# Second layer's attentions: biases scaled ahead on ScalarE, scores and maximum from one VectorE instruction

## Chip, core and metric

The program runs on one core of one Trainium2 chip. The metric is the device time of one execution in microseconds; of several executions the median is given. A profile is one execution, recorded instruction by instruction.

## What is computed

Two blocks in a row on 256 tokens of width 1024, all in 32-bit floats. The first block has two layers. Its second layer is what the change touches: it projects the normalised input to queries, keys and values of two attentions, called c and d in the kernel, of eight heads of 64 each:

```python
qc = _rmsnorm(_split_heads(q_c, N_HEADS), c_qnorm_g[i])
o_c = _nsa_attention(qc, ...)       # three branches: compressed, selected, window
qd = _rmsnorm(_split_heads(q_d, N_HEADS), d_qnorm_g[i])
o_d = _banded_attention(qd, kd, vd, slopes, SWA_WINDOW, d_sinks[i])
y = concatenate([o_c * silu(z_c), o_d * silu(z_d)])
x = x + y @ w_out[layer]
```

In each attention a score is the product of a normalised query and a key, divided by 8, minus a slope times the distance (a linear bias), masked, and goes through a softmax; d has a sink in the denominator. `_rmsnorm` divides by the root of the mean square, which is one number for each query and head. The second block (retention, dilated attention, a feed-forward part of width 4096) follows and is not touched.

## The kernel before, in words

All five engines run a program of their own, written out by hand, each in one fixed order; semaphores alone tie them together. TensorE's products are made from a high and a low part of each operand (three products for one), 256 columns at a time. A weight unit of 128x2048 is loaded by DMA (queue SP), its high part made by ScalarE (L1421, in `passing`, called ahead of whatever ScalarE waits for next) or for a few units by GpSimd (L673), and its low part by GpSimd (L683). TensorE takes the units in the order of a plan.

The attentions are cut into units (`attention_units`, L266): one unit is four heads of one block of 128 queries (qt 0 or 1) against its keys, 128 for qt 0, 256 for qt 1. Part c has two groups of heads x two query blocks = four steps, each with three units: branch 1 (selected), branch 2 (window), branch 0 (compressed, 15 keys). Part d has four steps of one unit. So the stage has 16 units; they are numbered from 0 here, 0 to 11 for c, 12 to 15 for d. qt alternates by step.

A unit goes through the engines like this:

- TensorE `scores(u)` (L936): four products, one for each head, into two banks of PSUM.
- VectorE `score_max(u)` (L1923 to L1967): for each of the four heads one SCALAR_TENSOR_TENSOR (L1946) that multiplies the scores by the reciprocal root of the query (`q_rstd`, one number for each partition) and adds the bias, then one TENSOR_REDUCE over all four for the negated maximum (L1955; L1958 for d and for branch 0, followed by a limit at L1961, or d's sinks at L1964 to L1967).
- ScalarE `exps(u)` (L1485 to L1498): four exponentials with the maximum as bias, which also sum.
- VectorE `normalise(u)`: reciprocal of the sum, for c times a gate, then the division (L1993).
- TensorE `transposes(u, r)` (L978), one or two rounds; ScalarE `transposed_out` copies them to SBUF (L1512).
- TensorE `mix(u)` (L1009) at a step's last unit; VectorE `mixed_out` (L2010).

`narrow_attention` orders the stage on each engine. TensorE: scores of unit i+2, transposes of unit i, the mix of unit i-1, then pieces of other products that fill the gap (`FILL_CD`, L63: the gates zc and zd, the first output products). ScalarE (L1581): a tanh of a gate if one is due, exponentials of unit i+1, copies of unit i's transposes. VectorE: normalise unit i, a gate, `mixed_out` of unit i-2, `score_max` of unit i+2.

Ahead of the stage ScalarE (L1677 to L1727) copies out and squares the queries and keys, makes their roots (`root`, L1451) and forms the compressed keys and values (`hidden_copy`, `hidden_silu`); VectorE turns a root into its reciprocal in place (`head_norm_end`, L1901 to L1909). The last attention of the second block, part a, already forms score and maximum with one instruction (L1934, `tensor_tensor_reduce`), with the constant 1.0 for a scale: it adds the bias to the scores and takes the maximum as it writes.

Of the kernel before, what the change touches and what calls it, by code (L numbers as in the profile page):

```python
# [63 lines left out]
    "N:kd E:zc0", "zc1.0 E:kd", "zc1.1", "E:zc1", "modA zd0.0.0", "zd0.0.1 E:modA", "",  # L64
    "zd0.1", "zd1.0 E:zd0", "", "zd1.1.0", "zd1.1.1", "L:y0", "H:0 E:zd1 L:y1", "H:1", "")]
PLACED = ("zd0", "zd1", *(f"wo1_{i}" for i in range(4)))
HEAD_B, HEAD_CD = ["bv1", "sp_bk1", "zb0"], ["vc2", "zc0", "sp_kd"]
# [247 lines left out]
def mixer_kernel(nc, a, out):  # L315
    ctx = ExitStack()
    with ctx:
# [42 lines left out]
        rstd = sb("rstd", [P, 512])  # L360
        q_rstd = sb("q_rstd", [P, 3, 2, 8])
        stat = sb("stat", [P, 3, 20])
        bn = sb("bn", [P, 2, 10])
# [55 lines left out]
        mT = place(4096, 8, S)  # L419

        linemask = dil_bias[0:AH].rearrange("p g h j -> p (g h j)")[:, AG * LINE:2 * AG * LINE].rearrange("p (g u) -> p g u", g=AG)
        onehot = dil_bias[0:32].rearrange("p g h j -> p (g h j)")[:, 0:AG * LINE].rearrange("p (g u) -> p g u", g=AG)
# [124 lines left out]
        def rstd_of(name):  # L547

            if name in K_NORMS:
                return rstd[:, 320 + 8 * K_NORMS.index(name):][:, 0:8]  # L550
            if name in STREAM:
                return stream_rstd
            return q_rstd[:, dict(b=0, c=1, d=2)[name[1] if name[0] == "q" else "b"], int(name[2])]

        def key_groups(name):
# [843 lines left out]
        def _(act):  # L1399
# [51 lines left out]
            def root(name):  # L1451
                if name in COLUMNS:
                    act.wait_ge(norm_var, NORM_AT[name] + 1)
                    nc.scalar.activation(rstd_of(name), rstd_of(name), ACT.Sqrt).then_inc(norm_sqrt, 1)
                    return
                if name in STREAM:
                    act.wait_ge(norm_sum, NORM_AT[name] + 1)
                    act.wait_ge(norm_done, NORM_AT[name])
                    nc.scalar.activation(stream_rstd, st[:, 0:4], ACT.Sqrt, bias=eps, scale=1.0 / D).then_inc(norm_sqrt, 1)
                    return  # L1460
                v = rstd[:, 0:NORM_W.get(name, 512)]
                act.wait_ge(norm_var, NORM_AT[name] + 1)
                nc.scalar.activation(v, v, ACT.Sqrt).then_inc(norm_sqrt, 1)
# [21 lines left out]
            def exps(u):  # L1485
# [10 lines left out]
                if part == "d":  # L1496
                    last = nc.scalar.activation(s[:, 12:16], s[:, 12:16], ACT.Exp)
                last.then_inc(exp_done, 1)  # L1498

            def transposed_out(u, rounds):  # L1500
# [80 lines left out]
            def narrow_attention(units, fill):  # L1581

                exps(units[0])
                for i, u in enumerate(units):
                    for name in prompt(fill[i]):
                        between(name)
                    if i + 1 < len(units):
                        exps(units[i + 1])
                    transposed_out(u, range(key_tiles(u)))  # L1590
                    for name in late(fill[i]):
                        between(name)
                    for name in fill[i]:
                        if name[1] != ":":
                            passing(name.split(".")[0])
# [115 lines left out]

            hidden_copy(0, "hidk")
            head_squares("qd0", fl(qdT[:, 0:2]))
            hidden_silu(0, "hTk", "c_k_b1")
# [5 lines left out]
            nc.scalar.activation(sq[:, 0:30], kcn, ACT.Square).then_inc(norm_sq, 1)  # L1720
            hidden_silu(1, "hTv", "c_v_b1")
            head_squares("qd1", fl(qdT[:, 2:4]))
            table(ACT.Sqrt)
# [106 lines left out]
        def _(dve):  # L1830
# [72 lines left out]
            def head_norm_end(name, src, dst, gain):  # L1903
                if name in COLUMNS:
                    dve.wait_ge(norm_sqrt, NORM_AT[name] + 1)
                    if name in Q_NORMS:
                        dve.wait_ge(*evacuated(src))
                    V.reciprocal(rstd_of(name), rstd_of(name)).then_inc(norm_done, 1)
                    return  # L1909
# [13 lines left out]
            def score_max(u):  # L1923
# [7 lines left out]
                if part == "a":  # L1931
# [8 lines left out]
                    return  # L1940
                for i in range(4):
                    f, bi = divmod(i, 2)
                    h = 2 * (2 * at + bi) + f if part == "b" else 2 * at + bi + 4 * f
                    bias = cmp_bias[:, qt, h, :] if part == "c" and br == 0 else (swa if part == "d" else alibi)[:, h, S - n:S]
                    i8 = 4 * qt + 2 * bi + f
# [7 lines left out]
                dve.wait_ge(sc_free, u + 1)  # L1953
                if part == "b" or part == "c" and br:
                    V.tensor_reduce(s[:, 4:8], e[:, :, 0:n], AX.X, ALU.max, negate=True).then_inc(mx_ready, 1)  # L1955
                    return
                top = st[:, S + 12 + 4 * (u % 3):S + 12 + 4 * (u % 3) + 4]
                own.did(V.tensor_reduce(top, e[:, :, 0:n], AX.X, ALU.max, negate=True))  # L1958
                own.settle()
# [656 lines left out]
```

## Time and profile before

| what | us |
|---|---|
| runs | 897.33, 896.04, 895.83 (median 896.04) |
| profiled execution | 893.14, of which the span of its instructions is 891.4 |
| TensorE (PE) busy | 865.0, 97% of the span |
| VectorE (DVE) busy | 418.7, 47% |
| ScalarE (ACT) busy | 456.8, 51% |
| GpSimd (POOL) busy | 673.7, 76% |

The stage of the change reaches from 205.9 to some 283 us of the span. The views read below are: busy times by stretches; instructions in the order of time, in which an instruction's idle time before it stands in brackets with what ended it; and groups of instructions by line and shape. In the groups the numbers behind the bar are busy time in us, then the mean ns of one, then idle time before them. A group's busy time counts each instant once, so busy time divided by the count is what one of several neighbours adds; the mean duration is longer, as neighbours overlap. Ends of matmuls are modelled.

### The profile page before, as it was taken

Reading aid. Unit: us, or ns where it says so; the run is one execution under the profiler, and the core shown is the slowest. Engines: PE = TensorE matmul, PEld = TensorE weight load, DVE = VectorE, ACT = ScalarE, POOL = GpSimd, SP = SyncE. Lnnn points to the kernel's source line nnn. Section 1 sums busy time; section 2 is a strip of 40 time slices with the busy share of each in tenths; the row PEclk is TensorE's granted clock in tenths of the full one; section 3 lists DMA queues with packets and bytes.
Section 4 is the critical chain, followed back from the end, with each engine's and each line's share of the span. In section 5 each row is a group of like instructions: output and inputs, shape, how many; then the busy total and the mean of one; then the engine's idle time right before and its main releaser. Section 6 shows DMA issues by size and latency. Waiting matters only on the chain.

```text
span 891.4 us, 16939 instructions
## 1 busy us (share of the span) xinstructions
PE 865.0 (97%) x6944; PEld 819.1 (92%) x6944; DVE 418.7 (47%) x967; ACT 456.8 (51%) x674; POOL 673.7 (76%) x552
## 2 busy tenths in 40 slices
PE   7999999998989999999999999999999999999997
PEld 6898899997878999889997799999999999999997
DVE  3899645635885666945464123131134652210001
ACT  3535667356565733353444556776335765544431
POOL 0987449758734799898768677768889899997880
PEclk9999999999999999999999999999999999999998
DMA  8855586884120398775765444445536555545421
GB/s 313 346 182 196 202 283 230 289 326 143 49 96 2 101 412 311 308 302 208 262 235 192 146 175 152 147 164 185 189 132 258 206 189 190 189 143 189 190 95 48
DMA packets 28484, 177.62 MB, mean 199 GB/s; under 512 B 3144, under 2 KB 5844, under 8 KB 8056
## 3 DMA queue, kind: packets, MB, share of 16 engines
q1 hardware_dynamic: 27112, 174.87, 53.8%
q10 hardware_dynamic: 1296, 1.68, 0.7%
q8 instruction: 55, 0.90, 0.4%
q14 instruction: 21, 0.17, 0.1%
HBM read 174.95 MB, written 3.43 MB: 200 GB/s over the span
## 4 chain that ended last, share of the span: by engine, by line
PE 92%; DVE 4%; ACT 2%; issue 1%; POOL 1%; DMA 1%; POOLq 0%; SPq 0%; DVEq 0%; ACTq 0%
PE proj L781 20%; PE proj L783 19%; PE proj L784 19%; PE proj L817 3%; PE proj L863 3%; PE proj L860 3%; PE proj L862 3%; PE mixed L1009 1%; PE proj L1130 1%; PE mixed L992 1%; PE scores L951 1%; PE transposed L978 1%; PE proj L841 1%; PE proj L843 1%; PE proj L844 1%
## 5 line engine op out<-in xcount | busy, mean ns | idle before, releaser
L683 POOL TENSOR_TENSOR w_lo<-raw,w_hi 128x512 fp32r<-128x512 f32 x348 | 445.2, 1322 | 123.6 <-ACT w_hi L1421 123.4
L783 PE MATMUL proj<-parts,w_lo 128*128 128x256 f32 x1016 | 284.4, 280 | 0.6 <-POOL w_lo L683 0.6
L781 PE MATMUL proj<-parts,w_hi 128*128 128x256 f32 x968 | 275.4, 285 | 0.5 <-POOL w_lo L683 0.3
L784 PE MATMUL proj<-parts,w_hi 128*128 128x256 f32 x968 | 270.4, 279 | 0.0
L1421 ACT ACTIVATE w_hi<-raw 128x2048 fp32r<-128x2048 f32 x84 | 160.9, 1915 | 108.5 <-DMA raw<-in_weights 59.0
L783 PEld LDWEIGHTS proj<-parts,w_lo 128*128 128x128 f32 x1016 | 191.1, 188 | 1.7 <-POOL w_lo L683 0.8
L781 PEld LDWEIGHTS proj<-parts,w_hi 128*128 128x128 f32 x968 | 181.9, 188 | 3.5 <-issue 2.1
L784 PEld LDWEIGHTS proj<-parts,w_hi 128*128 128x128 f32 x968 | 182.5, 189 | 0.0
L683 POOL TENSOR_TENSOR w_lo<-arena,w_hi 128x512 fp32r<-128x512 f32 (+2 forms) x56 | 67.7, 1258 | 29.0 <-ACT w_hi L1421 29.0
L1433 ACT ACTIVATE arena<-proj 128x512 f32<-128x512 f32 x32 | 18.9, 596 | 53.0 <-PE proj L784 36.3
L781 PE MATMUL proj<-hid_hi,w_hi 128*128 128x256 f32 x160 | 45.1, 282 | 0.0
L784 PE MATMUL proj<-hid_lo,w_hi 128*128 128x256 f32 x160 | 45.1, 282 | 0.0
L860 PE MATMUL proj<-w_hi,parts 128*128 128x512 f32 x112 | 45.0, 402 | 0.0
L783 PE MATMUL proj<-hid_hi,w_lo 128*128 128x256 f32 x160 | 44.9, 280 | 0.0
L863 PE MATMUL proj<-w_hi,parts 128*128 128x512 f32 x112 | 44.3, 396 | 0.0
L862 PE MATMUL proj<-w_lo,parts 128*128 128x512 f32 x112 | 44.3, 395 | 0.0
L2467 DVE SCALAR_TENSOR_TENSOR xT<-proj,mod,xT 128x256 f32<-128x256 f32 x8 | 3.9, 484 | 79.7 <-PE proj L784 79.7
L683 POOL TENSOR_TENSOR w_lo<-raw,w_hi_a 128x512 fp32r<-128x512 f32 x28 | 37.2, 1366 | 4.0 <-ACT w_hi_a L1421 3.9
L683 POOL TENSOR_TENSOR w_lo<-raw,w_hi_b 128x512 fp32r<-128x512 f32 x20 | 26.3, 1348 | 10.6 <-ACT w_hi_b L1421 10.5
L2487 DVE SCALAR_TENSOR_TENSOR scores<-proj,tmp 128x512 f32<-128x512 f32 x14 | 9.8, 699 | 44.1 <-ACT tmp L1805 44.1
L783 PEld LDWEIGHTS proj<-hid_hi,w_lo 128*128 128x128 f32 x160 | 30.3, 189 | 0.0
L784 PEld LDWEIGHTS proj<-hid_lo,w_hi 128*128 128x128 f32 x160 | 30.0, 188 | 0.0
(438 smaller groups left out, 2125.7 us busy)
## 6 DMA issues: line engine op xcount, KB each, us to landing
raw<-in_weights SPq DMA_DIRECT2D x106, 1024.0 KB, 5.0
arena<-in_weights SPq DMA_DIRECT2D x31, 1024.0 KB, 7.3
wide<-in_weights SPq DMA_DIRECT2D x9, 1024.0 KB, 6.9
probT<-in_weights SPq DMA_DIRECT2D x8, 1024.0 KB, 6.0
dil_lines<-dil_line SPq DMA_DIRECT2D x1, 2304.0 KB, 12.8
prob<-in_weights SPq DMA_DIRECT2D x2, 1024.0 KB, 5.6
dil_bias<-dil_lines SPq DMA_DIRECT2D x1, 1536.0 KB, 10.8
xT<-in_x SPq DMA_DIRECT2D x4, 256.0 KB, 5.9
```

Of the source, the lines that this page charges most:

```text
L683: nc.gpsimd.tensor_tensor(lo_slots[RAW_AT[n]][:, at], raw_slots[RAW_AT[n]][:, at], hi_slots[HI_AT[m]][:, at].bitcast(F32), ALU.subtract).t ...
L781: nc.tensor.matmul(dst, whi, h, start=first, stop=False)
L783: nc.tensor.matmul(dst, wlo, h, start=False, stop=False)
L784: last = nc.tensor.matmul(dst, whi, lo[:, k, :], start=False, stop=stop)
L817: last = nc.tensor.matmul(pair["banks"][i][:, S * j:S * j + S], w[low][:, k, P * j:P * j + P], parts[:, part, k, :], start=fresh, stop=fin ...
L841: nc.tensor.matmul(dst, parts[:, 0, k, at], whi[:, k, 0:n], start=first, stop=False)
L860: nc.tensor.matmul(banks[t], parts[:, 0, kk, at], whi[:, k, :], start=kk == 0, stop=False)
L862: nc.tensor.matmul(banks[t], parts[:, 0, kk, at], wlo[:, k, :], start=False, stop=False)
L863: last = nc.tensor.matmul(banks[t], parts[:, 1, kk, at], whi[:, k, :], start=False, stop=kk == KD - 1)
L1421: nc.scalar.activation(hi_slots[HI_AT[m]][:, 0:kt * w], raw_slots[RAW_AT[n]][:, 0:kt * w], ACT.Copy) \
L1433: nc.scalar.activation(dst, b[:], fn, scale=scale).then_inc(free_of(name), 1)
L2487: V.scalar_tensor_tensor(square, bank(name)[:], 0.0, r, ALU.max, ALU.mult).then_inc(free_of(name), 1)
```

## The change

With r the reciprocal root, the score r x (q k) + bias is written as (q k + bias x root) x r. ScalarE multiplies the biases by the root ahead of time; VectorE's instruction adds, multiplies by r and takes the maximum. The roots are kept in a table of their own (`q_rms`). The scaled biases of the first query block lie in a free part of `dil_bias`; those of the second replace the bias in place. c's sets of eight activations each stand ahead of the squares of qd0 and of qd1. d's four sets of four stand in the attention's loop, behind the copies of units 2 and 7 (qt 0) and ahead of those of units 6 and 12 (qt 1). The maximum is then taken from four numbers.

```diff
+SCALE_BEFORE, SCALE_BEHIND = {6: (0, 1), 12: (1, 1)}, {2: (0, 0), 7: (1, 0)}
...
+        q_rms = sb("q_rms", [P, 2, 2, 8])
...
+        first_bias = dil_bias[:].rearrange("p g h j -> p (g h j)")[:, 2048:3072].rearrange("p (a h j) -> p a h j", a=2, h=4)
...
+        def root_of(name):
+            return q_rms[:, "cd".index(name[1]), int(name[2])] if name[0] == "q" else rstd_of(name)
+        def bias_of(part, at, qt, i):
+            f, b = divmod(i, 2)
+            return first_bias[:, at, i] if qt == 0 else dict(c=alibi, d=swa)[part][:, 2 * at + b + 4 * f, :]
...
-                    nc.scalar.activation(rstd_of(name), rstd_of(name), ACT.Sqrt).then_inc(norm_sqrt, 1)
+                    nc.scalar.activation(root_of(name), rstd_of(name), ACT.Sqrt).then_inc(norm_sqrt, 1)
...
+            def scale_bias(part, at, qt):
+                act.wait_ge(norm_sqrt, NORM_AT[f"q{part}{at}"] + 1)
+                if qt:
+                    act.wait_ge(sem(f"{part}_bias"), 2 * at + 1)
+                elif part == "d":
+                    act.wait_ge(const_in, 16 * 2)
+                    act.wait_ge(sc_free, [u for u in PART["c"] if UNITS[u][4:6] == (at, 0) and UNITS[u][2]][-1] + 1)
+                for i in range(4):
+                    f, b = divmod(i, 2)
+                    i8 = 4 * qt + 2 * b + f
+                    last = nc.scalar.activation(bias_of(part, at, qt, i), bias_of(part, at, 1, i)[:, S - P * (qt + 1):S], ACT.Copy,
+                                                scale=q_rms[:, "cd".index(part), at, i8:i8 + 1])
+                last.then_inc(sem(f"{part}_bias"), 1)
...
                         exps(units[i + 1])
+                    if u - PART["c"][0] in SCALE_BEFORE:
+                        scale_bias("d", *SCALE_BEFORE[u - PART["c"][0]])
                     transposed_out(u, range(key_tiles(u)))
+                    if u - PART["c"][0] in SCALE_BEHIND:
+                        scale_bias("d", *SCALE_BEHIND[u - PART["c"][0]])
...
             hidden_copy(0, "hidk")
+            for qt in range(2):
+                scale_bias("c", 0, qt)
             head_squares("qd0", fl(qdT[:, 0:2]))
...
             hidden_silu(1, "hTv", "c_v_b1")
+            for qt in range(2):
+                scale_bias("c", 1, qt)
             head_squares("qd1", fl(qdT[:, 2:4]))
...
-                    V.reciprocal(rstd_of(name), rstd_of(name)).then_inc(norm_done, 1)
+                    V.reciprocal(rstd_of(name), root_of(name)).then_inc(norm_done, 1)
...
+                if part == "d" or part == "c" and br:
+                    dve.wait_ge(sem(f"{part}_bias"), 2 * at + qt + 1)
+                    for i in range(4):
+                        f, bi = divmod(i, 2)
+                        i8 = 4 * qt + 2 * bi + f
+                        ins = V.tensor_tensor_reduce(out=e[:, i, 0:n], in0=sc[f][:, S * bi:S * bi + n], in1=bias_of(part, at, qt, i),
+                                                     scale=q_rstd[:, "bcd".index(part), at, i8:i8 + 1], scalar=-3e38,
+                                                     op0=ALU.add, op1=ALU.max, accum_out=s[:, 8 + i:9 + i])
+                    ins.then_inc(sc_free, 1)
+                    dve.wait_ge(sc_free, u + 1)
+                    if part == "c":
+                        V.tensor_reduce(s[:, 4:8], s[:, 8:12].unsqueeze(2), AX.X, ALU.max, negate=True).then_inc(mx_ready, 1)
+                        return
...
-                own.did(V.tensor_reduce(top, e[:, :, 0:n], AX.X, ALU.max, negate=True))
+                own.did(V.tensor_reduce(top, e[:, :, 0:n] if part == "c" else s[:, 8:12].unsqueeze(2), AX.X, ALU.max, negate=True))
```

## Rows read from the trace of the kernel before

**Rows 1.** Busy times by stretch: length, PE, PEld, DVE, ACT, POOL; granted clock; DMA share, GB/s
```profile
205.90:283.00 77.10, 67.69 (x658) 59.63 (x659) 60.14 (x176) 45.73 (x167) 50.27 (x54) 1.00 0.17 61
...
283.00:310.00 27.00, 27.00 (x229) 27.00 (x229) 15.16 (x39) 18.25 (x33) 15.07 (x12) 1.00 0.23 79
310.00:400.00 90.00, 90.00 (x581) 81.24 (x581) 62.73 (x94) 36.31 (x29) 85.09 (x65) 1.00 0.84 326
```

**Rows 2.** TensorE in the order of time, transposes of the stage that waited
```profile
227.13 0.66 PE L978 MATMUL proj<-cols,prob 128*128 128x128 f32 x4 [0.74 <-DVE prob L1993]
...
230.53 0.63 PE L978 MATMUL proj<-cols,wide 128*128 128x128 f32 x4 [0.20 <-ACT probT L1512]
...
237.32 0.66 PE L978 MATMUL transposed<-cols,prob 128*128 128x128 f32 x4 [0.95 <-DVE prob L1993]
...
250.65 0.66 PE L978 MATMUL proj<-cols,prob 128*128 128x128 f32 x4 [0.89 <-DVE prob L1993]
...
262.36 0.66 PE L978 MATMUL transposed<-cols,prob 128*128 128x128 f32 x4 [2.18 <-DVE prob L1993]
...
272.76 0.66 PE L978 MATMUL proj<-cols,prob 128*128 128x128 f32 x4 [0.80 <-DVE prob L1993]
```

**Rows 3.** VectorE in the order of time, unit 4's scores and maximum
```profile
222.54 1.66 DVE L1946 SCALAR_TENSOR_TENSOR wide<-scores,q_rstd,arena 128x256 f32<-128x256 f32 x4 [0.62 <-PE scores L964]
224.30 1.22 DVE L1955 TENSOR_REDUCE stat<-wide 128x4 f32<-128x1024 f32 x1
225.44 0.17 DVE L1984 RECIPROCAL sums<-stat 128x4 f32<-128x4 f32 x1
```

**Rows 4.** Groups of VectorE by line and shape, 205.9 to 283 us
```profile
L1946 DVE SCALAR_TENSOR_TENSOR wide<-scores,q_rstd,arena 128x256 f32<-128x256 f32 x12 | 5.0, 476 | 1.2 <-PE scores L964 1.2
...
L1946 DVE SCALAR_TENSOR_TENSOR prob<-scores,q_rstd,arena 128x128 f32<-128x128 f32 x16 | 4.5, 344 | 0.2 <-PE scores L964 0.2
...
L1993 DVE TENSOR_TENSOR wide<-wide,sums 128x1024 f32<-128x1024 f32 x3 | 3.7, 1220 | 0.1
...
L1955 DVE TENSOR_REDUCE stat<-wide 128x4 f32<-128x1024 f32 x2 | 2.4, 1220 | 0.2
...
L1955 DVE TENSOR_REDUCE stat<-wide 128x4 f32<-128x512 f32 x2 | 1.4, 686 | 0.2
```

**Rows 5.** Groups of VectorE in the last attention, 496 to 590 us
```profile
L1934 DVE CUSTOM_DVE_ANT_0 prob<-scores,dil_bias 128x256 f32<-128x256 f32 x9 | 3.3, 420 | 5.8 <-PE scores L951 5.8
...
L1934 DVE CUSTOM_DVE_ANT_0 wide<-scores,dil_bias 128x128 f32<-128x128 f32 x6 | 1.4, 288 | 0.8 <-PE scores L951 0.8
...
L1939 DVE TENSOR_REDUCE stat<-stat 128x1 f32<-128x3 f32 x8 | 1.3, 156 | 0.3
```

**Rows 6.** ScalarE in the order of time, at the places of the new activations
```profile
189.70 0.60 ACT L1444 ACTIVATE sq<-proj 128x512 f32<-128x512 f32 x1 [2.64 <-PE proj L784]
...
192.19 0.46 ACT L1705 ACTIVATE probT<-proj,cols 128x30 f32<-128x30 f32 x2
...
199.81 0.60 ACT L1444 ACTIVATE sq<-proj 128x512 f32<-128x512 f32 x1 [3.71 <-PE sums L921]
...
225.87 0.60 ACT L1522 ACTIVATE arena<-proj 128x512 f32<-128x512 f32 x1 [2.12 <-PE proj L1065]
...
265.46 0.60 ACT L1512 ACTIVATE probT<-transposed 128x512 f32<-128x512 f32 x1 [2.17 <-PE mixed L1009]
```

**Rows 7.** Groups of ScalarE by line and shape, whole program
```profile
L1494 ACT ACTIVATE prob<-prob,stat 128x256 f32<-128x256 f32 x20 | 9.9, 497 | 6.4 <-DVE stat L1955 5.5 <-DVE stat L1967 0.9
...
L1494 ACT ACTIVATE prob<-prob,stat 128x128 f32<-128x128 f32 x20 | 7.8, 395 | 0.6 <-DVE stat L1955 0.6
...
L1793 ACT ACTIVATE h<-xT,cols 128x256 f32<-128x256 f32 x8 | 4.0, 496 | 0.0
```

**Rows 8.** GpSimd in the order of time, ahead of the stage
```profile
185.91 7.79 POOL L683 TENSOR_TENSOR w_lo<-arena,w_hi 128x512 fp32r<-128x512 f32 x8 [9.36 <-ACT w_hi L1421]
196.17 5.01 POOL L683 TENSOR_TENSOR w_lo<-raw,w_hi 128x512 fp32r<-128x512 f32 x4 [2.47 <-ACT w_hi L1421]
```

More of the change, by code:

```diff
@@ L1940, in score_max @@
                     return
-                for i in range(4):
+                if part == "d" or part == "c" and br:
[11 more added lines that the diff above has]
+                        return
+                for i in range(4) if part == "b" or part == "c" and br == 0 else ():
                     f, bi = divmod(i, 2)
                     h = 2 * (2 * at + bi) + f if part == "b" else 2 * at + bi + 4 * f
-                    bias = cmp_bias[:, qt, h, :] if part == "c" and br == 0 else (swa if part == "d" else alibi)[:, h, S - n:S]
+                    bias = cmp_bias[:, qt, h, :] if part == "c" else alibi[:, h, S - n:S]
                     i8 = 4 * qt + 2 * bi + f
@@ L1953, in score_max @@
                 dve.wait_ge(sc_free, u + 1)
-                if part == "b" or part == "c" and br:
+                if part == "b":
                     V.tensor_reduce(s[:, 4:8], e[:, :, 0:n], AX.X, ALU.max, negate=True).then_inc(mx_ready, 1)
```

## The prediction

> **What bounds the kernel now.** I read the views in the order of their grain: first the engines' busy time by stretches, then the idle time before TensorE's transposes, then what VectorE and ScalarE do just before them. The changed code runs in the second layer's attentions. There, from 205.9 to 283 us, TensorE is busy for 67.69 of 77.10 us; behind it TensorE is full, 27.00 of 27.00 us and then 90.00 of 90.00 us [rows 1]. The granted clock is 1.00 in all three stretches, so the clock is no term of the sum. A microsecond taken from TensorE's waits in the stage should therefore reach the end of the program, as long as what follows hangs on TensorE's own progress.
>
> VectorE is busy 60.14 us of the same 77.10, in one queue with TensorE and ScalarE: scores, maximum, exponentials, division, transposes. I number the 16 units of this stage from 0: twelve of part c (three to each of four steps), then four of d. Before unit 3, 6, 9, 12 and 14 the first transpose waits for VectorE's division (line L1993): 0.74, 0.95, 0.89, 2.18 and 0.80 us, together 5.56 us; before unit 4 it waits 0.20 us for ScalarE [rows 2]. Those five waits are what a faster VectorE can win. The waits before units 0 and 1 are not counted: they stand behind the table load of ScalarE and behind a unit that the change leaves as it is.
>
> **What VectorE is spared.** Twelve units are touched: c's branches 1 and 2 (eight) and d (four), six of 128 keys and six of 256. In each, four SCALAR_TENSOR_TENSOR are followed by one TENSOR_REDUCE over their whole output. For 256 keys the four begin at 222.54, the reduction at 224.30 and the next instruction at 225.44 [rows 3]: the reduction holds VectorE for 1.14 us, 0.08 less than the 1.220 us of its row [rows 4]. With the same overlap that of 128 keys holds it for 0.686 - 0.08 = 0.61 us. I take the same for d, whose reductions have the same shapes. What is put in their place is a reduction over four numbers, for which the nearest row is the one over three in the last attention: 0.156 us [rows 5], or 0.08 with the overlap. The saving is 1.06 us and 0.53 us, for twelve units 6 x 1.06 + 6 x 0.53 = 9.5 us. d's minimum with the sinks and the copies stay.
>
> The new instruction that adds, scales and takes the maximum runs today in the last attention, with a constant for its scale. By busy time and count it costs 3.3 / 9 = 0.37 us for 256 keys and 1.4 / 6 = 0.23 us for 128 [rows 5]; the present one, which has a per-partition scale, costs 5.0 / 12 = 0.42 and 4.5 / 16 = 0.28 us [rows 4]. No row has the new one with a per-partition scale. The lower bound is the constant's price, 0.05 us less on each of 48, another 2.4 us. For the upper bound I take it to be as slow as twice the present one, 0.84 and 0.56 us. I take the present instruction's price, the nearest row, because the per-partition scale that the new one gets is an operand that the present one already carries: no difference between the two.
>
> One thing could speak against it: a running maximum might halve the rate. The rows say no: from 128 to 256 keys the new instruction grows from 288 to 420 ns, by 132 ns, the present one from 344 to 476, by 132 ns too [rows 4, 5]. 
> - Unit 3 (0.74): a 1.14 us reduction stands right ahead of the division. The wait goes, and unit 4 becomes late: its exponentials follow ScalarE's tanh at 225.87 [rows 6], which hangs on a product of TensorE and doesn't move. Tanh and four exponentials, some 0.5 us each [rows 6, 7], end at 225.87 + 0.5 + 2.0 = 228.4; VectorE then needs two small operations (0.2 us each, an estimate from the 0.156 us of the reduction over three numbers [rows 5]) and the division, 1.220 us [rows 4], so unit 4's first transpose comes at about 230.1 to 230.2 instead of 230.53 [rows 2]. Up to here 0.35 us are won.
> - Unit 6: two reductions of 128 keys stand ahead, 2 x 0.53 against a wait of 0.95. All of it.
> - Unit 9: two of 256 keys, 2 x 1.06 against 0.89. All of it.
> - Unit 12: VectorE itself waits for the scores of unit 13, which TensorE issues, so only unit 13's own reduction counts: 1.06 of 2.18, and 1.1 us of wait stay.
> - Unit 14: one of 256 keys, 1.06 against 0.80. All of it.
>
> The sum is 0.35 + 0.95 + 0.89 + 1.06 + 0.80 = 4.05 us. With the constant's price unit 12 gives another 0.2 us; the matmuls' ends are modelled, so that each wait may be longer than its row by up to 0.2 us, which I enter as +0.2 in all: 4.25 us.
>
> **What ScalarE is given.** 32 activations that copy with a per-partition scale from SBUF to SBUF. The nearest row is such a copy of 128x256, 496 ns; those of 128x128 are shorter by what the exponentials show, 497 - 395 = 102 ns, so some 394 ns [rows 7]. Neighbours overlap by 0.1 us, so four cost 1.6 and four of the short ones 1.2 us; a set of eight with the wait for its own first half (0.15 us) is 2.95 us.
> - c's first set goes ahead of qd0's squares, where ScalarE idled 2.64 us [rows 6]: 0.3 us too long. Behind those squares ScalarE loads a table and, at 192.19, forms the hidden values for which TensorE waits, so these 0.3 us are TensorE's as well. The next weight's high parts stand behind the set and come 2.95 us later; GpSimd, which takes them up, is at that time still at the low parts of the unit before, the first four of its eight from 185.91 to 193.7 [rows 8], so nothing more is due.
> - c's second set goes ahead of zc0's high parts and of qd1's squares, before which ScalarE idled 3.71 us [rows 6]. It fits with 0.7 us to spare. GpSimd's low parts of zc0 then begin at 199.1 instead of 196.17 and take 5.01 us [rows 8], to 204.1, for a product that begins with the stage at 205.9. Nothing. Without that cover it would cost up to 2.95 us.
> - d's four sets cost 1.2, 1.6, 1.2 and 1.6 us, and each stands where ScalarE idled 2.1 to 2.5 us for TensorE: the first and the last of the four places are ahead of 225.87 (2.12) and 265.46 (2.17) [rows 6]. As unit 12 is early by 1.06 us only against TensorE's own order, the last place keeps about 1.1 us for its 1.6. I enter nothing, and keep 0.5 us for the range. The waits of VectorE for these biases come one unit or more behind the scaling.
>
> Square roots go to a table of their own, the reciprocals read it: no instruction more, no cost. No DMA is moved.
>
> **The sum** is 4.25 - 0.3 = 3.95, say 4.0 us less. The profiled execution takes 893.14 us (span 891.4, 1.7 us around it), 2.9 us below the median of the three runs, 896.04. 893.14 - 4.0 = 889.1 us for a profile like this one, and 892.0 us against the median. About 0.2%, 1.8 us, is what a measurement of this kernel can tell from no change.
>
> **Rivals.**
> 1. *The gain is given back behind the stage, or TensorE only waits for something else.* For it: from 310 to 400 us DMA is 84% busy, GpSimd 85.09 of 90 us [rows 1]; should either set the pace there, an early start is waited off. Against it: TensorE has no gap in those 117 us, and the loads there are released by TensorE's and VectorE's steps, which come earlier too. In the stage itself each of d's scalings may hold a transposed copy by up to 0.5 us, four times 2 us. Time: 893.5 to 896, 894.2 as a middle.
> 2. *The new instruction is dearer with its per-partition scale* (ends slower). It decides from the point at which four cost as much as four present ones and the reduction's saving: 0.42 + 1.06 / 4 = 0.68 us for 256 keys and 0.28 + 0.53 / 4 = 0.41 us for 128, 1.5 to 1.6 times the present. At the upper bound (0.84, 0.56) each unit is 4 x 0.16 or 4 x 0.15 us longer than now, 12 x 0.62 = 7.4 us; as of the 9.5 us saved 4.05 are TensorE's, 3.2 of these 7.4 are, and 0.3 at the entry: 899.5 us. For it speaks only that no row has this form; against it the equal growth of both instructions.
> 3. *Half rate.* If the maximum cost a second pass over the elements, 132 ns more for each 128, four of 256 keys would cost 1.06 us more, four of 128 keys 0.53 us: exactly what the reductions save. Nothing won, 0.3 us lost at the entry: 896.3 us. The Trainium skill's rule named above would give this, if it held for a source in PSUM; the rows of the last attention speak against it.
> 4. *The change doesn't do what it says:* ScalarE isn't idle in the right places and c's two sets lie wholly on the path, 5.9 us against 4.25: 897.7 us. The idle times ahead of both squares [rows 6] speak against it.
>
> **How the numbers follow.** Forecast 0.74 (890.9 to 893.3: constant's price and no loss at the entry below, d's last scaling and 0.8 us of other waits above). Rival 1: 0.14, half of it still over 0.2% faster. Rivals 3 and 4: 0.03 each. Rival 2: 0.06. Faster: 0.74 + 0.07 = 0.81; same: 0.07 + 0.03 (rival 3) = 0.10; slower: 0.03 + 0.06 = 0.09. The range takes the forecast, widened by 0.6 us for the scatter of the runs, and the better half of rival 1: 890.3 to 894.6.
>
> **What would show it.** Right: no reduction of 512 or 1024 numbers at the maximum of c's branches 1 and 2 and of d; the new instruction below 0.42 us for 256 keys; the waits before units 3, 6, 9 and 14 gone, some 1.1 us before unit 12; the stage's end (now about 283 us) 4 us earlier, and qd0's squares 0.3 us later. Wrong: the new instruction at 0.5 us or more; transposed copies behind scalings; TensorE's gaps in 283 to 400 us.

## The result and the profile after

The changed kernel takes 888.93 us (median of six runs, 887.66 to 893.35), the kernel before 896.25 us on the same chip (six runs, 895.67 to 897.68): a ratio of 0.9923 (95% interval [0.9900, 0.9947]), 7.3 us or 0.8% less. Faster was forecast, but 892.0 us, and the range ended at 890.3. The profiled execution of the changed kernel is its fastest, 887.66 us (span 885.9), 5.5 us below the profiled execution before.

The busy times of the same stretches as in [rows 1]: length, PE, PEld, DVE, ACT, POOL, granted clock, DMA share, GB/s.

```profile
205.90:283.00 77.10, 71.50 (x697) 63.79 (x696) 52.33 (x227) 53.95 (x190) 49.62 (x54) 1.00 0.16 57
283.00:310.00 27.00, 27.00 (x231) 27.00 (x230) 16.79 (x48) 19.43 (x30) 19.81 (x16) 1.00 0.36 128
310.00:400.00 90.00, 89.99 (x574) 80.50 (x573) 64.16 (x89) 34.83 (x24) 84.59 (x66) 1.00 0.85 328
```

VectorE lost 7.81 us of work in the stage and ScalarE took on 8.22; TensorE is busy for 3.81 us more of the same 77.10, whose end now holds 4 to 5 us of what follows the stage. Behind the stage TensorE is as full as it was.

These are the transposes that still wait for a division or a transposed copy from unit 3 on, where [rows 2] had six; the middle one is unit 10's, which waited 0.20 us before the change too, though [rows 2] leaves it out. The waits before units 3, 6, 9 and 14 are gone. Unit 4's has grown from 0.20 to 0.66 us, unit 12's has fallen from 2.18 to 1.18.

```profile
229.42 0.66 PE L990 MATMUL proj<-cols,wide 128*128 128x128 f32 x4 [0.66 <-DVE wide L2041]
251.16 0.63 PE L990 MATMUL proj<-cols,wide 128*128 128x128 f32 x4 [0.20 <-ACT probT L1539]
258.49 0.66 PE L990 MATMUL transposed<-cols,prob 128*128 128x128 f32 x4 [1.18 <-DVE prob L2041]
```

VectorE by line and shape in the stage, against [rows 4]. Line 1981 is the new instruction, line 1987 the reduction over four numbers that is left of 1024 and 512.

```profile
L1981 DVE CUSTOM_DVE_ANT_0 wide<-scores,arena,q_rstd 128x256 f32<-128x256 f32 x12 | 5.1, 481 | 2.7 <-PE scores L976 2.7
...
L1981 DVE CUSTOM_DVE_ANT_0 prob<-scores,dil_bias,q_rstd 128x128 f32<-128x128 f32 x16 | 4.6, 346 | 0.2
L1981 DVE DVE_READ_ACCUMULATOR2_ANT stat<- 128x1 f32 x48 | 4.0, 83 | 0.0
...
L1987 DVE TENSOR_REDUCE stat<-stat 128x4 f32<-128x4 f32 x8 | 1.3, 157 | 0.3
```

By busy time and count the new instruction costs 5.1 / 12 = 0.43 us for 256 keys and 4.6 / 16 = 0.29 us for 128, the price of the one it replaces. Unit 4, whose four scores, reduction and next instruction [rows 3] shows before:

```profile
221.79 0.48 DVE L1981 CUSTOM_DVE_ANT_0 wide<-scores,arena,q_rstd 128x256 f32<-128x256 f32 x1 [1.70 <-PE scores L976]
...
223.53 0.16 DVE L1987 TENSOR_REDUCE stat<-stat 128x4 f32<-128x4 f32 x1
223.60 0.18 DVE L2032 RECIPROCAL sums<-stat 128x4 f32<-128x4 f32 x1
```

From the first score to the instruction behind the reduction it takes 1.81 us instead of 2.90: 1.09 us saved.

ScalarE in the order of time, against [rows 6]: line 1523 is the scaling, line 1456 the squares, line 1549 the tanh.

```profile
185.16 1.28 ACT L1523 ACTIVATE dil_bias<-arena,q_rms 128x128 f32<-128x128 f32 x4
186.53 1.72 ACT L1523 ACTIVATE arena<-arena,q_rms 128x256 f32<-128x256 f32 x4
188.15 1.05 ACT L1433 ACTIVATE w_hi<-arena 128x1024 fp32r<-128x1024 f32 x1
189.10 0.57 ACT L1456 ACTIVATE sq<-proj 128x512 f32<-128x512 f32 x1
...
199.09 0.60 ACT L1456 ACTIVATE sq<-proj 128x512 f32<-128x512 f32 x1 [0.65 <-PE sums L933]
...
222.81 1.27 ACT L1523 ACTIVATE dil_bias<-arena,q_rms 128x128 f32<-128x128 f32 x4
225.12 0.60 ACT L1549 ACTIVATE arena<-proj 128x512 f32<-128x512 f32 x1 [1.04 <-PE proj L1077]
...
259.33 1.70 ACT L1523 ACTIVATE arena<-arena,q_rms 128x256 f32<-128x256 f32 x4
261.59 0.60 ACT L1539 ACTIVATE probT<-transposed 128x512 f32<-128x512 f32 x1 [0.56 <-PE mixed L1021]
```

The first set of c leaves no idle time ahead of qd0's squares, the second leaves 0.65 us of 3.71, and behind d's sets ScalarE still idles for TensorE: no transposed copy is held up.

**Where the 5.5 us of the profiled pair lie.** TensorE issues the same matmuls in the same order in both kernels, so the start of one matmul can be compared between the traces. The matmul that starts at 20 us before starts 0.21 us earlier after; from there to 185 us, before anything of the change runs, another 0.62 us are won, and from 700 to 885 us, in the last feed-forward part, 0.70. The stage itself, 215 to 273 us, gives 4.10. So the stage is what was forecast, and 1.3 us were won where no instruction was changed. On top of that the medians differ by 1.8 us more than the profiled pair. These two remainders are what most of the experiments are about.

### The profile page after: what moved, and what is told of

It reads as the page before. It is cut to its first block, busy times and chain, and to the rows that moved or that the text cites. A ratio compares the mean times of both kernels' runs of the same rounds, so it can differ in the third digit from the quotient of the medians.

```text
span 885.9 us, 17029 instructions
## 1 busy us (share of the span) xinstructions
PE 863.3 (97%) x6944; PEld 817.0 (92%) x6944; DVE 409.0 (46%) x1015; ACT 468.3 (53%) x706; POOL 674.3 (76%) x552
## 4 chain that ended last, share of the span: by engine, by line
PE 93%; ACT 2%; DVE 2%; issue 1%; POOL 1%; DMA 1%; POOLq 0%; SPq 0%; DVEq 0%; ACTq 0%
PE proj L793 20%; PE proj L795 19%; PE proj L796 19%; PE proj L829 4%; PE proj L872 3%; PE proj L874 3%; PE proj L875 3%; PE mixed L1021 1%; PE transposed L990 1%; PE scores L976 1%; PE proj L1142 1%; PE mixed L1004 1%; PE scores L963 1%; PE proj L853 1%; PE proj L855 1%
## 5 line engine op out<-in xcount | busy, mean ns | idle before, releaser
L793 PEld LDWEIGHTS proj<-hid_hi,w_hi 128*128 128x128 f32 x160 | 30.2, 188 | 0.0
```

Source lines behind the costliest of these rows:

```text
L793: nc.tensor.matmul(dst, whi, h, start=first, stop=False)
```

## The experiments

Two theories at first. **A:** the change is worth its stage; the rest is that the timed runs of the two kernels had different granted clocks. **B:** some 7 us are the change's own, at every clock. Experiments 1 to 4 ran on one chip, 5 to 8, 9 to 11 and 12 on one other each; a run's clock is the granted clock of TensorE averaged over its span; every ratio is against runs of the kernel before on the same chip.

**1. The kernel before, twice.** No edit.

> The kernel before, once more, as if it were a change: how far two sets of runs of one kernel lie apart, and whether the time of a run goes with its granted clock. Theory A (the change gains 4 to 5 us, the rest of the 7.3 us between the medians is that the runs of before had a lower granted clock than its profiled execution): ratio within 0.9985 to 1.0015, runs from 893 to 898 us, and the ones near 893 have a clock of 0.997 or 0.998, those near 896 one of 0.994 or 0.995. Rival B (7 us are the change's own): runs near 896 at every clock, 0.997 included.

Measured: 896.67 us against 895.68, ratio 1.0013 [1.0000, 1.0025]. None of its twelve runs had a clock above 0.996. On the four chips the kernel before ran 58 times beside the experiments: the ten runs with a clock of 0.997 (eight of them on the first chip) have a median of 893.70 us, the other 48 one of 896.25. Theory A's half of it holds. The trace of one of this set's runs (896.51 us, clock 0.994) shows where it differs from the profiled one before (893.14 us): 0.9 us within the first 20 us, 1.6 us between 262 and 273 us, 0.5 us between 350 and 410 us, and 0.8 us behind 884 us, where the low clock at the end of the program reaches its last products (granted clock 0.81 from 885 to 890 us of this run). That end counts in a run's clock as well: experiment 10's profiled run has 0.996, though its granted clock is 1.00 from 20 to 880 us. So the runs below 0.997 are not only those with a loss in the stage. The busy times behind 260 us, first of the kernel before as profiled, then of this run:

```profile
260.00:265.00 5.00, 2.82 (x46) 2.47 (x44) 4.59 (x19) 2.17 (x9) 0.00 (x0) 1.00 0.62 213
265.00:270.00 5.00, 4.24 (x41) 3.25 (x37) 4.13 (x9) 4.20 (x15) 1.28 (x1) 1.00 0.00 0
```

```profile
260.00:265.00 5.00, 2.81 (x25) 2.16 (x25) 4.59 (x15) 2.17 (x9) 0.00 (x0) 0.84 0.67 213
265.00:270.00 5.00, 4.84 (x50) 4.05 (x46) 2.51 (x8) 2.14 (x6) 0.95 (x1) 0.82 0.00 0
```

The granted clock is 0.84 and 0.82 instead of 1.00: part of both stretches ran at 1.2 GHz, right behind unit 12's wait of 2.19 us.

**2. The changed kernel, once more.** No edit.

> The changed kernel, once more. Theory A: at equal granted clock 4 to 5.5 us less than the kernel before, so a ratio of 0.994 to 0.9955 if the clocks of both sets are alike, and the last mixing instruction of part d ends 4 to 5 us earlier than before. Rival B: ratio 0.9905 to 0.993 again, also at equal clocks.

Measured: 890.27 us, ratio 0.9940 [0.9922, 0.9958]; the stage 4.15 us shorter. At a clock of 0.997 and more the changed kernel's four runs of both sets have a median of 888.17 us, so 5.5 us less than before at that clock. This lies at the upper end of what was expected under theory A; the ratio's interval still reaches B's 0.993, but 5.5 us at equal clocks are not its 7. Yet A's sum does not close: the stage gives 4.1 of the 5.5 us. This execution has its own stretch at the low clock, ahead of the stage and not in it:

```profile
205.00:210.00 5.00, 4.99 (x36) 4.59 (x34) 1.89 (x12) 1.39 (x4) 4.29 (x5) 0.66 0.44 180
...
260.00:265.00 5.00, 4.21 (x54) 3.50 (x55) 3.99 (x18) 4.44 (x16) 0.00 (x0) 1.00 0.57 210
```

**3 and 4. Either part alone.**

```diff
 only c:
-SCALE_BEFORE, SCALE_BEHIND = {6: (0, 1), 12: (1, 1)}, {2: (0, 0), 7: (1, 0)}
+SCALE_BEFORE, SCALE_BEHIND = {}, {}
...
-                if part == "d" or part == "c" and br:
+                if part == "c" and br:
...
 only d:
-            for qt in range(2):
-                scale_bias("c", 0, qt)
...
-                if part == "d" or part == "c" and br:
+                if part == "d":
```

> The change in part c's branches 1 and 2 alone, part d as before. Theory A: the waits before units 3, 6 and 9 go, unit 4 keeps some 0.6 us, units 12 and 14 keep 2.2 and 0.8 us; stage 2.2 us shorter, entry 0.1 us longer: 2.1 us less, ratio about 0.9977. Rival B (a gain of 3 us or more outside the waits of these units): ratio below 0.996 here or with part d alone.

> The change in part d alone, part c as before, and no scaling ahead of the stage. Theory A: the wait before unit 12 falls from 2.2 to 1.1 us and the one before unit 14 goes: 1.9 us less, ratio about 0.9979, nothing changed before unit 12. Rival B: ratio below 0.996 here or with part c alone.

Measured: part c alone 892.17 us, ratio 0.9962 [0.9948, 0.9975]; part d alone 892.13 us, ratio 0.9954 [0.9936, 0.9972]. In the traces the stage is 2.18 us shorter with c and 1.97 us with d, together 4.15, about the whole change's 4.10. The waits before units 12 and 14 with c alone, and those before units 3, 6, 9 and 12 with d alone, in the order of time:

```profile
259.65 0.66 PE L990 MATMUL transposed<-cols,prob 128*128 128x128 f32 x4 [2.19 <-DVE prob L2041]
...
270.05 0.66 PE L990 MATMUL proj<-cols,prob 128*128 128x128 f32 x4 [0.82 <-DVE prob L2041]
```

```profile
228.51 0.66 PE L990 MATMUL proj<-cols,prob 128*128 128x128 f32 x4 [0.75 <-DVE prob L2037]
...
238.69 0.66 PE L990 MATMUL transposed<-cols,prob 128*128 128x128 f32 x4 [0.95 <-DVE prob L2037]
...
252.02 0.66 PE L990 MATMUL proj<-cols,prob 128*128 128x128 f32 x4 [0.90 <-DVE prob L2037]
...
262.76 0.66 PE L990 MATMUL transposed<-cols,prob 128*128 128x128 f32 x4 [1.18 <-DVE prob L2037]
```

With c alone units 12 and 14 keep their waits, with d alone units 3, 6 and 9 keep theirs. So the waits are those of theory A. But each half gained some 3.5 us in the medians, not 2, and part d's ratio lies below the 0.996 that was named for theory B (its interval reaches above it). Both have the 0.5 to 0.6 us between 20 and 185 us, and the 0.70 between 700 and 885. What they share, and the kernel before lacks, is the new tile for the roots (128 bytes in each partition), allocated ahead of the statistics and the arena.

**5 and 6. The tile without the change, and the change with the tile out of the way.**

```diff
 the tile alone, in the kernel before:
         q_rstd = sb("q_rstd", [P, 3, 2, 8])
+        q_rms = sb("q_rms", [P, 2, 2, 8])
...
 the tile last, in the changed kernel:
-        q_rms = sb("q_rms", [P, 2, 2, 8])
...
         arena = sb("arena", [P, ARENA])
+        q_rms = sb("q_rms", [P, 2, 2, 8])
```

> The kernel before with nothing but the new tile for the roots (128 bytes in each partition, never used) allocated where the change allocates it, so that the tiles behind it, the arena among them, lie 128 bytes further on. All four profiles with any part of the change show TensorE's matmuls outside the stage quicker by a few ns each: 0.5 us between 20 and 185 us, 0.7 us between 690 and 884 us. Theory C (that is the place of the tiles): the same 0.5 and 0.7 us here, stage unchanged, in all 1.3 to 1.6 us less, ratio 0.998 to 0.999. Rival D (it is the other program, its text or its semaphores): no such drift, ratio 1.000 within 0.001.

> The changed kernel with the tile of the roots allocated last, so that every other tile lies where it lay before the change. Theory C: no drift between 20 and 185 us nor between 690 and 884 us, the stage 4.1 us shorter, in all 3.9 to 4.1 us less than before, ratio 0.9955 or a little above. Rival D: the drift is there, 5.5 us less, ratio 0.994.

Measured, by the starts of the same matmuls in us against the profiled execution before (a minus is time won in that stretch; experiments 9 to 12 follow below):

| kernel | 20 to 185 | 185 to 206 | 206 to 215 | 215 to 273 | 700 to 885 |
|---|---|---|---|---|---|
| before, again (1) | 0.00 | 0.00 | -0.08 | +1.61 | 0.00 |
| the tile alone (5) | -0.60 | +0.11 | +1.17 | +1.59 | -0.70 |
| changed, as profiled | -0.62 | +0.12 | -0.04 | -4.10 | -0.70 |
| changed, again (2) | -0.59 | +0.24 | +1.01 | -4.15 | -0.70 |
| changed, tile last (6) | -0.03 | +0.17 | -0.05 | -4.12 | 0.00 |
| arena alone 128 bytes on (9) | -0.60 | +0.08 | -0.07 | -4.12 | -0.70 |
| arena 32 bytes on (10) | -0.30 | +0.15 | -0.05 | -4.15 | -0.63 |
| two copies fewer in d (11) | -0.25 | +0.08 | -0.08 | -4.46 | -0.70 |
| arena 256 bytes on (12) | +0.05 | +0.18 | -0.07 | -4.10 | 0.00 |

Theory C holds to 0.03 us in both directions: the tile alone wins the 1.3 us, and the change without the shift does not have them. All nine profiled kernels whose arena lies 128 bytes further on win 0.70 us between 700 and 885 us, and eight of them 0.5 to 0.7 us between 20 and 185 us; the ninth, experiment 11's, loses 0.35 us once between 30 and 40 us and wins 0.60 from there on. One group of TensorE shows it, 208 equal matmuls between 25 and 180 us, in the kernel before, with the tile alone, and in the changed kernel with the tile last:

```profile
L783 PE MATMUL proj<-parts,w_lo 128*128 128x256 f32 x208 | 58.6, 282 | 0.6 <-POOL w_lo L683 0.6
```

```profile
L784 PE MATMUL proj<-parts,w_lo 128*128 128x256 f32 x208 | 58.2, 280 | 0.6 <-POOL w_lo L684 0.6
```

```profile
L795 PE MATMUL proj<-parts,w_lo 128*128 128x256 f32 x208 | 58.6, 282 | 0.6 <-POOL w_lo L695 0.6
```

Two nanoseconds for each, though neither the weights (`w_lo`) nor the other operand (`parts`) were moved: both are allocated ahead of the new tile. Other engines do use the arena in that time: GpSimd makes low parts from weights that lie there in some 51 of the 165 us, and on these falls more than half of the time won (0.34 of 0.62 us in the changed kernel). That is a trail and no cause, as the rest is won where GpSimd does not read the arena.

The medians missed their expectations. The tile alone takes 895.81 us, ratio 0.9995 [0.9986, 1.0004]; its profiled execution (896.40 us) loses 1.17 us at the entry of the stage and 1.59 us behind unit 12, with a granted clock of 0.66 from 205 to 210 us and of 0.70 from 265 to 270, and its eleven runs have clocks of 0.993 and 0.995. The change with the tile last takes 890.29 us, ratio 0.9938 [0.9922, 0.9954], which is the ratio that was named for rival D, without D's drift; its five runs have 0.997 and 0.998.

**7. The reduction put back behind the new instruction.**

```diff
-                        V.tensor_reduce(s[:, 4:8], s[:, 8:12].unsqueeze(2), AX.X, ALU.max, negate=True).then_inc(mx_ready, 1)
+                        V.tensor_reduce(s[:, 4:8], e[:, :, 0:n], AX.X, ALU.max, negate=True).then_inc(mx_ready, 1)
...
-                own.did(V.tensor_reduce(top, e[:, :, 0:n] if part == "c" else s[:, 8:12].unsqueeze(2), AX.X, ALU.max, negate=True))
+                own.did(V.tensor_reduce(top, e[:, :, 0:n], AX.X, ALU.max, negate=True))
```

> The changed kernel, with the maximum taken once more by the reduction over all scores behind the new instruction, as before the change; everything else stays. Theory A: the reductions are the whole gain, so the waits before units 3, 6, 9, 12 and 14 come back at 0.7, 1.0, 0.9, 2.2 and 0.8 us, each within 0.3, and the stage is as long as before or up to 0.5 us longer. Rival (the gain comes from the order of ScalarE's or VectorE's work around the scaling): the stage stays 2 us or more shorter than before.

Measured: 895.41 us, in a single run. All five waits are back:

```profile
228.51 0.66 PE L990 MATMUL proj<-cols,prob 128*128 128x128 f32 x4 [0.73 <-DVE prob L2041]
...
238.78 0.66 PE L990 MATMUL transposed<-cols,prob 128*128 128x128 f32 x4 [1.03 <-DVE prob L2041]
...
252.08 0.66 PE L990 MATMUL proj<-cols,prob 128*128 128x128 f32 x4 [0.87 <-DVE prob L2041]
...
263.88 1.11 PE L990 MATMUL transposed<-cols,prob 128*128 128x128 f32 x4 [2.24 <-DVE prob L2041]
```

```profile
275.76 0.66 PE L990 MATMUL proj<-cols,prob 128*128 128x128 f32 x4 [0.90 <-DVE prob L2041]
```

Up to unit 12 the stage is 0.11 us longer than before, and behind unit 12's wait the clock falls as in experiment 1 (1.48 us lost). The reductions are the whole gain of the stage: with them put back nothing of the 4.1 us is left.

**8. No scaling.** ScalarE's copies are left out; the biases come unscaled, so their multiplication by the root is missing.

```diff
...
             f, b = divmod(i, 2)
-            return first_bias[:, at, i] if qt == 0 else dict(c=alibi, d=swa)[part][:, 2 * at + b + 4 * f, :]
+            return dict(c=alibi, d=swa)[part][:, 2 * at + b + 4 * f, :][:, S - P * (qt + 1):S]
...
-                    dve.wait_ge(sem(f"{part}_bias"), 2 * at + qt + 1)
```

> The changed kernel without ScalarE's scaled copies: the biases are added unscaled, which leaves the multiplication of the biases by the root out. Theory A: the stage's waits as in the changed kernel (unit 12 at 1.2, unit 4 at 0.7 us), and 0.1 to 0.3 us less ahead of the stage, in all 0 to 0.3 us. Rival (the scalings hold transposed copies or the entry): 0.5 us or more.

Measured: 890.40 us, in a single run; the stage 4.12 us shorter than before, with 0.73 us ahead of unit 4 and 1.18 ahead of unit 12. From 185 to 206 us it has +0.11, where the kernels with c's scaling have +0.08 to +0.24. With the arena at its old place two kernels with the scaling have +0.17 and +0.18 (6 and 12), the one without it 0.00 (1). So the 32 activations cost TensorE at most 0.2 us.

**9, 10 and 12. What of the place matters.**

```diff
 9:
-        q_rms = sb("q_rms", [P, 2, 2, 8])
...
         tmp = sb("tmp", [P, 2, 512])
+        q_rms = sb("q_rms", [P, 2, 2, 8])
         arena = sb("arena", [P, ARENA])
...
 10 (12 with 64 numbers in place of 8):
-        q_rms = sb("q_rms", [P, 2, 2, 8])
...
+        sb("spare", [P, 8])
         arena = sb("arena", [P, ARENA])
+        q_rms = sb("q_rms", [P, 2, 2, 8])
```

> The changed kernel with the tile of the roots allocated right ahead of the arena: the arena still lies 128 bytes further on than before the change, the three small tiles ahead of it (sums, statistics, temporaries) lie where they lay. Theory C1 (the arena's place makes TensorE's matmuls quicker): drift of 0.6 us between 20 and 185 us and of 0.65 us between 700 and 885 us against the kernel before, as in the changed kernel. Rival C2 (it is one of the small tiles): no drift at either place. The stage is 4.1 to 4.2 us shorter in both cases.

> The changed kernel with the roots last and 32 spare bytes ahead of the arena, which then begins at a multiple of 256 bytes (it lay 224 behind one before the change, 96 behind one after it). Theory C1 with a rule of alignment: a drift of 0.6 us or more between 20 and 185 us and of 0.65 us or more between 700 and 885 us. C1 without one (only the shift of 128 bytes helps): something between 0 and those. Rival C2: none. The stage is 4.1 to 4.2 us shorter in each case.

> The changed kernel with the roots last and 256 spare bytes ahead of the arena, which then lies, like before the change, 224 bytes behind a multiple of 256. Theory E (what counts is the place within 256 bytes): no drift, as in the kernel with the tile of the roots last. Rival F (any other place than the old one is quicker, by a larger period or by distance): 0.3 us or more between 20 and 185 us and 0.6 us between 700 and 885 us. The stage is 4.1 to 4.2 us shorter in both cases.

Measured: 889.31 us, 889.21 us and 890.19 us, ratios 0.9924 [0.9899, 0.9949], 0.9917 [0.9893, 0.9940] and 0.9939 [0.9917, 0.9961]. The rows of the table decide: the arena alone brings the whole drift (C1), at 32 bytes half of it ahead of the stage and nearly all of it at the end, and at 256 bytes none (E). By these four places what counts is the arena's place within 256 bytes, and a multiple of 256 is not better than the place that the change happened to give it.

**11. Two copies fewer in each unit of d.**

```diff
-                own.did(V.tensor_tensor(cut(top, 2), cut(top, 2), down, ALU.min))
+                own.did(V.tensor_tensor(cut(s[:, 4:8], 2), cut(top, 2), down, ALU.min))
                 own.settle()
-                own.did(V.tensor_copy(s[:, 4:8], top))
...
-                    own.did(V.tensor_copy(factor, s[:, 12:16]))
-                    own.settle()
-                    own.did(V.tensor_tensor(factor, s[:, 8:12], factor, ALU.add))
+                    own.did(V.tensor_tensor(factor, s[:, 8:12], s[:, 12:16], ALU.add))
```

> The changed kernel with two of VectorE's copies of four numbers left out in each unit of part d (the minimum with the sink is written where the exponentials read it, and the sum with the sink's share reads it there). Theory A: unit 12's transposes wait for unit 13's maximum and for their own division, so each copy is worth its pitch there: the wait of 1.18 us falls to 0.9 us, nothing else moves, 0.3 us less in all, which the times alone can't show. Rival (the wait hangs on ScalarE's exponentials or on the scores): the wait stays at 1.1 us or more.

Measured: 889.13 us, ratio 0.9913 [0.9890, 0.9937], and unit 12's wait as expected:

```profile
258.51 0.66 PE L990 MATMUL transposed<-cols,prob 128*128 128x128 f32 x4 [0.91 <-DVE prob L2038]
```

The 0.27 us are in the trace and too small for the times: experiments 9 to 11 lie within 0.2 us of each other, between the two medians of the changed kernel.

## Why the prediction was right and wrong

**The stage: right, unit by unit.** By the starts of the same matmuls units 3 and 4 together gave 0.34 us (forecast 0.35), unit 6 0.84 (0.95), unit 9 0.96 (0.89), unit 12 0.98 (1.06) and unit 14 0.98 (0.80): 4.10 us against 4.05, or 4.25 with the allowance. The replaced wait came where it was forecast, before unit 4, and 0.66 us long. VectorE's own saving was right too: by the starts of its instructions c's units give 1.08 and 0.54 us each (the first two, behind which VectorE idles, taken like the others) and d's 0.99 and 0.46, together 9.4 us against the 9.5 of the sum.

**The new instruction: right.** It was entered at the price of the present one, 0.42 and 0.28 us, and costs 0.43 and 0.29; its own sign, below 0.42 for 256 keys, was set a hundredth too tight. The form with a per-partition scale lasts 61 ns longer than the one with a constant (481 against 420 ns [rows 5]), and the replaced instruction lasted as long (476 ns). Rival 2 would have needed 0.68 us. From 128 to 256 keys it grows by 135 ns (346 to 481), so rival 3's second pass is not there either, now shown for this form. The Trainium skill's halved throughput ("Vector Engine (DVE) Microarchitecture Reference", section 7) is stated for two sources in SBUF that are not bf16; with one of them in PSUM the trace shows none, as was read.

**ScalarE: right, a little too dear.** Four copies took 1.28 and 1.72 us (forecast 1.2 and 1.6). The loss at the entry was entered at 0.3 us; at most 0.2 of it reached TensorE (experiment 8). One row was misread: all eight low parts of [rows 8] lie between 185.91 and 193.7 us, not the first four. The argument stands: behind the change the eight follow each other without a gap as before, in 7.78 us. D's four sets cost nothing. Rival 4 falls by this, rival 1 by the stretches behind the stage: the 0.5 us lost between 350 and 410 us are lost by the kernel before as well when it runs again (0.47), so they are not the change's.

**The step that failed is "889.1 us for a profile like this one, and 892.0 us against the median"**, with its premise that the clock is no term of the sum. It carries the stage's gain over to the median as if everything outside the stage stayed as it is. The 4.0 us of the sum measured 5.5 in the profiled pair and 7.3 in the medians. Two terms are missing:

- *The tile's place*, 1.3 us (0.6 ahead of the stage, 0.7 at the end), with another 0.2 in each of 273 to 350 and 410 to 700 us in the kernels whose arena was moved by 128 bytes. The prediction costed the "table of their own" at no instruction and so at nothing. This is shown (experiments 5, 6, 9, 12). With it the profiled pair closes: 0.2 us ahead of 20 us, 0.6, 4.1, 0.2 + 0.2 and 0.7 won, 0.1 lost at the entry and 0.5 between 350 and 410 us, where nearly every execution is that much slower than the profiled one before: 5.5 us less.
- *The granted clock in the median run.* The prediction read a clock of 1.00 from an execution that had no loss behind unit 12, and took the 2.9 us by which that execution lies below the median for an offset common to both kernels. In 48 of 58 runs the kernel before has a clock below 0.997 and a median of 896.25 us, 2.55 more than in the other ten; the one trace of such a run loses 0.9 us at the start, 1.6 behind unit 12, 0.5 between 350 and 410 us and 0.8 at the end. All three profiled kernels that begin late (0.9 us or more within the first 20 us) and keep part d's long waits have this loss (experiments 1, 5 and 7), none of the three that begin late with short ones (2, 4 and 8). So where a run has this loss, the shorter wait would be worth 1.6 us more than itself; how many runs have it no row shows. Against it stands a loss of 1.0 to 1.2 us at 206 us, in all five late ones with the moved arena and not in experiment 1, which gives most of the tile's gain back in those runs.

Together: 896.05 us is the median of the 58 runs before, 889.68 that of the changed kernel's twelve, 6.4 us apart. At clocks of 0.997 and above it is 893.70 against 888.17. With the arena at its old place (experiments 6 and 12) eight of nine runs have such a clock (one of 22 of the kernel before on the same two chips), at a median of 890.19, 3.5 us less than before: this is what the change's own instructions are worth at equal clocks, and near the forecast 4.0. Against all runs of the kernel before on the same chips these two are 5.8 and 6.2 us quicker, with nothing won by the tile's place. So the change raises the clock of the runs, and in the medians some 2 us more than the stage's 4.1 are won without the place: this much the runs show, though not how these 2 us are divided between the stretch behind unit 12, the start and the end.

What stays open: why a few bytes in the arena's place change the time of matmuls that don't read it, why it brings the loss at 206 us, and what decides over the clock behind unit 12. It is not the wait alone: the kernel before as profiled and part c alone (experiment 3) have the long wait, do not begin late and lose nothing there. That the wait is a cause, and with it the way in which the change raises the clock, is read from which kernels show it and not shown; no run changed the wait and held the rest of the timing.

## What to carry to other kernels

A maximum that is taken by the instruction which forms the scores cost nothing here beside a read of the accumulator that the next instruction hides; count its gain only where TensorE waits, wait by wait, and ask what is late next. A new tile moves every tile behind it: allocate it last when a change is to be measured, and try places of a large tile by themselves. And carry a gain from one profiled execution to a median only after asking in how many runs the clock was as high as in that execution, since a wait removed may (it is not shown here) also save a stretch at 1.2 GHz behind it.

## What the runs showed of the hardware

- The place of a 74 KB tile within 256 bytes changes 208 equal matmuls from 282 to 280 ns, though their operands lie elsewhere; 128 bytes on wins 0.60 us in 165 us, 32 bytes 0.30, 256 bytes nothing (experiments 5, 6, 9, 10 and 12).
- Behind a wait of 2.2 us in an otherwise dense stage the granted clock was 0.84 and 0.82 over two stretches of 5 us, which cost 1.6 us (experiment 1). It happened in some executions of one program and not in others.
- The read of the accumulator, 83 ns, lies almost wholly beside the next instruction: with it, neighbours of 346 ns begin every 0.27 us (at 209.36, 209.63, 209.90 and 210.18 us in the changed kernel).
